# Gated two-branch decoder layer: output projection and LayerNorm once over all rows, a first stage in halves of 512 tokens, long runs for loads, kept convolution tokens

### What does this kernel compute?

```python
p = jnp.einsum('bsd,dc->bsc', x, w_in[l])
ua, va, za, xb, cb, bb, zb, ga, gb = jnp.split(p, splits, axis=-1)   # 9 x 2048 columns
ya = chunked_sgu(ua, va, ln_v_g[l], ln_v_b[l], w_s[l], b_s[l]) * jax.nn.silu(za)
yb = short_gated_conv(xb, cb, bb, conv_w[l], conv_b[l]) * jax.nn.silu(zb)
merged = (jax.nn.sigmoid(ga + b_gate_a) * jnp.einsum('bse,ed->bsd', ya, w_oa[l])
          + jax.nn.sigmoid(gb + b_gate_b) * jnp.einsum('bse,ed->bsd', yb, w_ob[l]))
out = jnp.einsum('bsd,de->bse', merged, w_out[l])
x = layer_norm(DN_ALPHA * x + out, ln_g[l], ln_b[l])

# chunked_sgu: gelu(u) * (tril(W_s,h) @ LN(gelu(v)) + b_h) in chunks of 128 tokens, 8 heads of 256
# short_gated_conv: h = cb * xb; bb * (conv_b + sum over k of conv_w[k] * h shifted by 2 - k tokens)
```

### What was edited?

The fourth stage leaves the passes and stands once behind both: the merged tile of pass 0 is stored to DRAM in bf16 while pass 0 runs, and is loaded into the memory of the second branch's result at the end; the 16 chunks run as pass 1's eight, then pass 0's eight. The first four chunks go column block by column block, the others chunk by chunk. Output weights lie in four places that come free one after another (a scratch area, the two halves of the input tile, the first branch's result) and are loaded in that order. The first stage does a head in two halves of 512 tokens. The host hands over weights and transposed input so that a load reads 16 KB in one run per partition. The last two values of the convolution input of pass 0 are kept for pass 1, which does no halo matmuls. The setup matmuls stand behind the first four projections, LayerNorm has four row tiles, and the last chunk is finished in quarters. Blocks 86 and 87 of pass 0 are issued between the quarters of the input reload for pass 1.

```diff
-    XT = view(XT_O, XT_B, BF16, "p (k t) -> p k t", k=KC)
+    XT = view(XT_O, XT_B, BF16, "p (q k t) -> p q k t", q=4, k=KC)
+    XH = view(XH_O, KC * HALO * 2, BF16, "p (k t) -> p k t", k=KC)
+
+    HC = view(HC_O, 16 * HALO * 4, F32, "p (g t) -> p g t", g=16)
     YA = view(YAB_O, YA_B, BF16, "p (k t) -> p k t", k=KC)
...
+
+    WO_OFF = [TR_O + 16384, XT_O, XT_O + KC * 1024, YAB_O]
+    WOUT = [view(WO_OFF[n], KC * 1024, BF16, "p (k c) -> p k c", k=KC) for n in range(4)]
+
+    MG0 = view(YAB_O + YA_B, YA_B, BF16, "p (k t) -> p k t", k=KC)
     MG = view(MG_O, YA_B, BF16, "p (k t) -> p k t", k=KC)
...
+
+    def x_half(k, t): return XT[:, 2 * t:2 * t + 2, k, :]
+    def x_chunk(k, c): return XT[:, c // 2, k, (c % 2) * 128:(c % 2) * 128 + 128]
+
+
+    d_chunks = [(1, c) for c in range(NCH)] + [(0, c) for c in range(NCH)]
+    d_order = [(ci, n) for n in range(4) for ci in range(4)]
+    d_order += [(ci, n) for ci in range(4, 2 * NCH) for n in range(4)]
+
+    d_place = {b: s for s, b in enumerate(d_order)}
...
-            return (pe_v, H * 8 + 8) if s % 3 == 0 else (pe_uz, H * 8 + 4 * (s % 3))
+            return (pe_v, H * 8 + 8) if s % 3 == 0 else (pe_uz, H * 8 + 4 + 2 * (s % 3))
...
+                for t in range(NTT):
+                    wv = slab(j) if t == 0 else SLABS[j % NSLAB]
+                    for c in range(4 * t, 4 * t + 4):
+                        n = H * 8 + c
+                        if h == 0 and c % 2 == 0:
+                            e.wait_ge(ld_x[c // 2], 16 * (p + 1))
+                        if h == 0 and p > 0 and c < 2:
+
+                            e.wait_ge(dve_c, p * 64)
+                        elif n >= 2:
+                            e.wait_ge(act_gv, n - 1)
+                        ins = group(ps[:, c % 2, 0:256], lambda k: x_chunk(k, c), lambda k: wv[:, k, :])
+                        ins.then_inc(pe_v, 1)
+                    if H == 0 and t == 0:
+
+                        e.wait_ge(dve_one, 1)
+                        e.wait_ge(pool_ws, 1)
+                        for half in range(2):
+                            e.matmul(ps[:, 4 + half, :], S_ONE, S_WSF2[:, half * 512:(half + 1) * 512],
+                                     start=True, stop=True).then_inc(pe_rw, 1)
+                    for kind in range(2):
+                        wu = slab(j + 1 + kind) if t == 0 else SLABS[(j + 1 + kind) % NSLAB]
+                        for dh in range(2):
+                            q = H * 8 + t * 4 + kind * 2 + dh
+                            if q >= 2:
+                                e.wait_ge(act_uz, q - 1)
+                            ins = group(half_out(2 + dh), lambda k: wu[:, k, dh * 128:(dh + 1) * 128],
+                                        lambda k: x_half(k, t))
+                            ins.then_inc(pe_uz, 1)
+                    e.wait_ge(dve_vh, H * 8 + t * 4 + 4)
+                    for dh in range(2):
+                        i = t * 2 + dh
+                        if H > 0:
+                            e.wait_ge(dve_mx, (H - 1) * 4 + i + 1)
+                        elif i < 2:
+                            e.wait_ge(dve_cc, 16)
+                        for c4 in range(4):
+                            ins = e.matmul(ps[:, 4 + i, c4 * 128:(c4 + 1) * 128],
+                                           A_VH[t * 4 + c4][:, dh * 128:(dh + 1) * 128], WSB[:, h, :],
+                                           start=True, stop=True)
+                        ins.then_inc(pe_m, 1)
 
             for jj in range(8):
...
-                        if b < 2:
+                        if b < 2 and p == 0:
...
-                            ins = group(ph, lambda k: ws[:, k, :], lambda k: XT[:, k, XOFF - HALO:XOFF])
+                            ins = group(ph, lambda k: ws[:, k, :], lambda k: XH[:, k, :])
...
-            e.wait_ge(dve_mg, (p + 1) * 32)
-            for c in range(NCH):
-                for n in range(4):
-                    m = (p * 8 + c) * 4 + n
-                    if c == 0:
-                        e.wait_ge(ld_wo[n], 16 * (p + 1))
-                    if c >= 2:
-                        e.wait_ge(dve_d, m - 7)
-                    else:
-                        e.wait_ge(dve_c, (p + 1) * 64)
-                    ins = group(ps[:, (c % 2) * 4 + n, :], lambda k: MG[:, k, c * 128:(c + 1) * 128],
-                                lambda k: WOUT[:, k, n * 512:(n + 1) * 512])
-                    ins.then_inc(pe_d, 1)
+        e.wait_ge(dve_mg, 64)
+        for s, (ci, n) in enumerate(d_order):
+            src, c = d_chunks[ci]
+            if ci == 0:
+                e.wait_ge(ld_wo[n], 16)
+            if ci == NCH and n == 0:
+                e.wait_ge(ld_mg, 16)
+            if s < 8:
+                e.wait_ge(dve_c, 128 - 8 + s + 1)
+            else:
+                e.wait_ge(dve_d, s - 7)
+            M = MG if src == 1 else MG0
+            ins = group(ps[:, s % 8, :], lambda k: M[:, k, c * 128:(c + 1) * 128], lambda k: WOUT[n][:, k, :])
+            ins.then_inc(pe_d, 1)
...
+            e.wait_ge(dve_nmr, X + 1)
+            xy = XY[X % NSLAB]
+            if X < 2 * NCH - 1:
+                e.activation(out=xy, in_=xy, func=AF.Identity, bias=STAT[:, so + 37:so + 38],
                              scale=STAT[:, so + 36:so + 37]).then_inc(act_n, 1)
+            else:
+                for n in range(4):
+                    blk = xy[:, n * 512:(n + 1) * 512]
+                    e.activation(out=blk, in_=blk, func=AF.Identity, bias=STAT[:, so + 37:so + 38],
+                                 scale=STAT[:, so + 36:so + 37]).then_inc(act_n, 1)
...
+                    if t == 0 and p == 1:
+                        if jj == 0:
+
+                            e.wait_ge(dve_ya, 64)
+                        e.wait_ge(dve_hs, 16)
+                        e.tensor_copy(out=hx[:, 0:2], in_=HC[:, g, :]).then_inc(dve_hc, 1)
...
+                        if p == 0:
+                            e.wait_ge(dve_cb, J * 4 + i + 1)
+                            e.tensor_copy(out=HC[:, g, :], in_=hx[:, 512:514]).then_inc(dve_hs, 1)
...
+        def residual(s):
+            ci, n = d_order[s]
+            so = d_base(ci)
+            blk = XY[ci % NSLAB][:, n * 512:(n + 1) * 512]
+            if n == 0:
+                e.wait_ge(ld_xy[ci % NSLAB], 16 * (ci // NSLAB + 1))
+            e.wait_ge(pe_d, s + 1)
+            e.scalar_tensor_tensor(out=blk, in0=blk, scalar=float(DN_ALPHA), in1=ps[:, s % 8, :],
+                                   op0=ALU.mult, op1=ALU.add).then_inc(dve_d, 1)
+            e.wait_ge(dve_d, s + 1)
+            e.bn_stats(out=STAT[:, so + n * 6:so + (n + 1) * 6], in_=blk).then_inc(dve_ds, 1)
...
+        last = 2 * NCH - 1
+        for s, (ci, n) in enumerate(d_order):
+            residual(s)
+            if n == 3:
+                moments(ci)
+                if ci >= 1:
+                    gain(ci - 1)
+        e.wait_ge(ld_lnb, 16)
+        for n in range(4):
+            blk = XY[last % NSLAB][:, n * 512:(n + 1) * 512]
+            e.wait_ge(act_n, last + n + 1)
+            e.tensor_tensor(out=blk, in0=blk, in1=LNG[:, n * 512:(n + 1) * 512], op=ALU.mult).then_inc(dve_g, 1)
+            if n % 2 == 1:
+                e.wait_ge(dve_g, last + n + 1)
+                e.tensor_tensor(out=blk, in0=blk, in1=LNB[:, n * 512:(n + 1) * 512],
+                                op=ALU.add).then_inc(dve_lb, 1)
 
 
...
-                        ).then_inc(ld_slab[j % NSLAB], 16)
+            e.dma_start(out=SLABS[j % NSLAB],
+                        in_=src[(col // 256) * 128:(col // 256 + 1) * 128, :].rearrange("p (k c) -> p k c", k=KC)).then_inc(ld_slab[j % NSLAB], 16)
...
+
         load_slab(0)
         load_x(0, 0)
         load_x(0, 1)
         load_slab(1)
+        load_slab(2)
         load_x(0, 2)
         load_x(0, 3)
-        load_slab(2)
...
-                e.wait_ge(dve_ve, H + 1)
-                e.tensor_tensor(out=rs_all(h), in0=ve_all(h), in1=NHALF, op=ALU.pow).then_inc(pool_rs, 1)
+                for t in range(NTT):
+                    e.wait_ge(dve_ve, H * 2 + t + 1)
+                    e.tensor_tensor(out=rs_all(h)[:, 4 * t:4 * t + 4], in0=ve_all(h)[:, 4 * t:4 * t + 4],
+                                    in1=NHALF[:, 0:4], op=ALU.pow).then_inc(pool_rs, 1)
                 load_slab(base + 3 * h + 4)
                 load_slab(base + 3 * h + 5)
-            for j in range(27, SLABS_PER_PASS):
+            for j in range(27, SLABS_PER_PASS - 2):
                 load_slab(base + j)
+                if p == 1 and j == 60:
+
+                    e.wait_ge(dve_yb, 64)
+                    load_wo(0)
             if p + 1 < NPASS:
-                e.wait_ge(pe_c, (p + 1) * 128 - 8)
                 for q in range(4):
+                    e.wait_ge(pe_c, (p + 1) * 128 - 8)
                     load_x(p + 1, q)
-            e.wait_ge(pe_c, (p + 1) * 128)
-            for n in range(4):
```

(184 more changed lines are left out.)

220 lines of the change are left out of this document (113 added, 107 removed).

### What did one profiled run look like?

One profiled execution on the slowest core, in us unless ns is written; L12 is line 12 of the kernel. 1 busy time (PEld: TensorE's weight loads), 2 busy tenths in 40 slices (PEclk: granted clock), 3 DMA queues, 4 the chain that ended last, 5 costly groups with the idle time before them and its releaser, 6 DMA issues.

```text
span 2970.1 us, 35748 instructions; the slowest of 8 cores (2948.1 to 2970.1 us)
## 1 busy us (share of the span) xinstructions
PE 2720.3 (92%) x14344; PEld 1349.7 (45%) x14596; DVE 764.4 (26%) x1380; ACT 428.7 (14%) x676; POOL 333.4 (11%) x245
## 2 busy tenths in 40 slices
PE   4999999999999999955979999999999999999476
PEld 2556644444444444422445655444444444444133
DVE  1334322232211111111623433223223111111134
ACT  0222211111110010000112222111111111011011
POOL 1011000000000000010321101000000000000014
PEclk7999999999999999987989999999999999999788
DMA  9766656667766777788376666566666666764743
GB/s 133 79 73 70 74 63 78 74 72 75 77 75 72 79 77 74 80 143 114 142 114 71 72 77 72 66 74 76 78 71 72 77 80 72 80 76 57 139 92 138
DMA packets 402066, 250.90 MB, mean 84 GB/s; under 512 B 3696, under 2 KB 397040, under 8 KB 397296
## 3 DMA queue, kind: packets, MB, share of 16 engines
q0 software_dynamic: 398592, 226.52, 63.8%
q1 hardware_dynamic: 3312, 22.09, 2.2%
HBM read 441.55 MB, written 16.78 MB: 154 GB/s over the span
## 4 chain that ended last, share of the span: by engine, by line
PE 89%; DMA 5%; issue 2%; another core or an unknown queue 1%; POOL 1%; ACT 1%; DVE 1%; POOLq 0%; ACTq 0%; DVEq 0%; SPq 0%
PE ps L173 89%; DMA arena<-w_out 3%; DMA arena<-xT 2%; POOL arena L581 1%; DMA arena<-w_in 1%; PE ps L214 0%; ACT arena L321 0%; DVE arena L433 0%; DMA arena<-wsT 0%; DVE arena L498 0%; POOL arena L540 0%; POOL arena L533 0%; DVE arena L513 0%; DVE arena L509 0%
## 5 line engine op out<-in xcount | busy, mean ns | idle before, releaser
L173 PE MATMUL ps<-arena 128*128 128x512 bf16 (+2 forms) x14084 | 2704.6, 350 | 217.8 <-DMA arena<-w_out 120.6
L173 PEld LDWEIGHTS ps<-arena 128*128 128x128 bf16 x14336 | 1333.5, 98 | 1583.1 <-issue 248.1
L533 POOL DMA_DIRECT2D arena<-w_in x144 | 166.0, 1153 | 1560.6 <-PE ps L173 1550.7
L489 DVE TENSOR_TENSOR arena<-arena,ps 128x512 f32<-128x512 f32 x128 | 88.0, 688 | 747.1 <-PE ps L173 747.1
L376 ACT ACTIVATE arena<-ps,arena 128x512 f32<-128x512 f32 x128 | 87.9, 687 | 732.8 <-PE ps L173 732.8
L427 DVE TENSOR_TENSOR arena<-arena 128x512 f32<-128x512 f32 x64 | 44.3, 692 | 339.2 <-ACT arena L336 339.2
L581 POOL TENSOR_TENSOR arena<-arena 128x2048 f32<-128x2048 f32 x16 | 76.2, 4761 | 292.2 <-DVE arena L498 292.1
L509 DVE SCALAR_TENSOR_TENSOR arena<-arena,ps 128x512 f32<-128x512 f32 x64 | 43.8, 685 | 218.7 <-PE ps L173 204.7
L364 ACT ACTIVATE arena<-ps 128x512 f32<-128x512 f32 x64 | 38.2, 597 | 387.8 <-PE ps L173 387.8
L478 DVE TENSOR_TENSOR arena<-arena 128x512 bf16<-128x512 f32 x64 | 44.3, 693 | 188.6 <-ACT arena L364 188.6
L358 ACT ACTIVATE arena<-arena 128x512 f32<-128x512 f32 x64 | 52.0, 813 | 198.2 <-DVE arena L456 198.2
(11 more groups left out here) (38 smaller groups left out, 504.1 us busy)
## 6 DMA issues: line engine op xcount, KB each, us to landing
arena<-w_in POOLq DMA_DIRECT2D x144, 1024.0 KB, 12.5
arena<-w_oa POOLq DMA_DIRECT2D x16, 1024.0 KB, 12.9
arena<-w_ob POOLq DMA_DIRECT2D x16, 1024.0 KB, 12.9
arena<-w_out POOLq DMA_DIRECT2D x8, 2048.0 KB, 55.5
arena<-xtok SPq DMA_DIRECT2D x16, 1024.0 KB, 5.8
out<-arena POOLq DMA_DIRECT2D x16, 1024.0 KB, 4.2
arena<-xT POOLq DMA_DIRECT2D x6, 1024.0 KB, 34.3
arena<-xT POOLq DMA_DIRECT2D x2, 1032.0 KB, 17.2
```

The lines of the kernel that those rows point to most:

```text
L173: ins = e.matmul(out, lhs(k), rhs(k), start=(k == 0), stop=(k == KC - 1))
L489: e.tensor_tensor(out=G, in0=G, in1=ps[:, r % 8, :], op=ALU.mult).then_inc(dve_c, 1)
L533: e.dma_start(out=SLABS[j % NSLAB], in_=src[:, col:col + 256].rearrange("(k p) c -> p k c", p=128)).then_inc(ld_slab[j % NSLAB], 16)
```

### What were the times without the change?

| what | value |
|---|---|
| time before, median of 3 runs | 3009.06 us (2983.66 to 3090.56) |
| the profiled execution's own time | 2971.65 us |
| its span on the slowest core (core 4) | 2970.1 us |
| TensorE busy | 2720.3 us (92%) |
| VectorE, ScalarE, GpSimd busy | 26%, 14%, 11% |
| chain that ended last | TensorE 89%, DMA 5% |
| halo matmuls (128x2), 1024 | 34.7 us busy |
| from the end of TensorE's last matmul to the end of the span | 23 us (2946.7 to 2970.1) |
| first matmul of the first projection | at 30.14 us |
| granted TensorE clock, mean of the core | 0.963 |

### What happened to the run time?

Run time went down by 6.8%.

The changed kernel takes 2781.4 us (median of 4 runs, lowest 2780.28; before, in the same comparison, 2996.36 us). The ratio is 0.932 with a 95% interval of 0.925 to 0.938; executions in which one die ran at a lower clock are left out of it, so it isn't the quotient of the medians. The profiled execution took 2780.94 us, with spans of 2771.4 to 2779.4 us on the eight cores; the mean granted clock of the slowest core went from 0.963 to 0.992.

What follows compares the result with a forecast made beforehand. The prediction took the kernel to be bound by TensorE, busy 92% of the span. 217 us removed less 31 added is 186, from the profiled 2971.65 us about 2786; plain runs lie slightly higher, so 2790 us, range 2745 to 2850.

Steps and rivals of the forecast that it cites:

- 217 us removed: Whole kernel: removed waits for weights and input, low clock, half the halo matmuls and part of the tail, together about 217 us.
- 31 us added: Pass boundary and first stage: 18 us idle, 8 us of low clock, perhaps 5 us for doubled hand-overs.
- the removed waits: Output weights, both passes: 120.6 us of waits go, because three of four blocks start while the gates are being multiplied.
- The low clock: Stretches after the removed waits: clock of 0.60 and 0.67 rises to 0.85 to 0.93, estimated 35 us saved over all.
- The pass boundary: Last two projection blocks of pass 0, queued behind the input reload: 18 us idle and 8 us of low clock added.
- a block behind the first LayerNorm: Projection block behind the first LayerNorm: its 17.7 us wait goes.
- The start: Transposed input: about 15 of 32.6 us of waits go, as the first half needs half the tokens and long runs land sooner.
- the tail: After the last matmul: 23 us becomes about 11, since the last chunk goes in quarters.
- the hand-overs of the half heads: First stage: halving it doubles its hand-overs between engines, perhaps 5 us added.
- The halo: Halo matmuls, 34.7 us in all: leaving out half saves 17 us.
- The large term: Waits for the output weights in both passes: 120.6 us removed.
- The rival of the forecast: Half heads: new dependencies stop TensorE 7 us in each of 32, 224 us, giving about 3010 us; slower by over 2%: 0.01.

### Why was the prediction right, and which of its terms were not?

The forecast was 2790 us, made of 217 us removed and 31 us added; the kernel came to 2781.4 us, and the span fell by 190.7 us where 186 were forecast.

**The main cause is the order of the work: TensorE no longer waits for output weights.** They cost 120.6 us of waits in two fourth stages, and the low clock behind the waits came on top; now nothing waits for them, and the fourth stage's matmuls take 221 us at clock 1.00, where the two stages took 145 and 144 us at 0.88 and 0.90. Waits and low clock (19 us, see below) are together about 140 us of the 190.7. Two runs tell it from quicker loads. The kernel before with the long runs alone took 2941.3 us, 37.5 us less than before, and still waited 97.4 us for output weights. The changed kernel with the short runs of before took 2818.4 us, 160.4 us less, and waited 2.0 us for them. (That kernel also has the kept convolution tokens and the half heads. No run takes either out; the trace prices the former at 14 us of matmuls and the shorter waits of the latter at 13 us.)

**Early loads are the smaller part of it.** The forecast put the removed waits down to loads that start while the gates are still being multiplied. It counted three such blocks; in fact all four start before the third stage ends. With all four asked for only at its end, as before, the changed kernel took 2817.1 us, 35.7 us more, with 33.0 us of waits. The rest of the saved waits, 97.4 - 33.0 = 64 us with long runs in both, comes from having the stage once and starting it column block by column block, so that the first block serves four chunks while the next one lands; no run parts these two.

**The low clock was rightly put in, but sized too large.** TensorE runs at 1.00 (2.4 GHz) while its matmuls follow one another, and the stretches with waits show means of 0.60 to 0.67, mixtures with the half rate of 1.2 GHz. The Trainium skill ("TensorE: Matmul & The Clock Gate", Part 1, "What's actually happening") tells of the same two rates, half when idle and full when busy; the trace agrees. The forecast estimated 35 us. On core 5, whose matmul records are complete, TensorE was busy 118.8 + 121.0 = 239.7 us with the two fourth stages before and 220.8 us with the same matmuls now: 19 us, and about 4 us more in the first stage of pass 1 behind them. A mean clock over a stretch with waits also counts the time in which TensorE stands idle, and there a low clock costs nothing.

**The pass boundary: its wait was sized well, its low clock too large.** The forecast took away 17.7 us for a block behind the first LayerNorm, and put in 18 us of idleness and 8 us of low clock, because two projection blocks stand behind the input reload. The new wait was 18.2 us. The half clock lasted 20.5 us, but TensorE worked in only 5.2 of them, so that it cost about 3 us. Only about half of the boundary's cost is the place in the queue: with the two blocks ahead of the reload the kernel took 2770.8 us, 10.6 us less, and two waits of 3.6 and 5.9 us stood at the start of pass 1 instead.

**The start gave more and the tail less than forecast.**

- The start was put at about 15 us (half of the first waits for the input). The stretch to the first projection and the first stage of pass 0 became 8.2 + 21.2 = 29.4 us shorter on core 5. About 20 us of it are the input: the first projection came 8.2 us earlier, and the waits for input behind it went from 13.1 to 1.0 us. With the long runs alone the two stretches were 11.6 us shorter, and with the rest of the change alone 6.8 us, so neither gives it by itself. A likely reason, not shown by itself: half heads need only half the input, and long runs bring that half sooner. The forecast also charged 5 us for the hand-overs of the half heads; there was no such cost. TensorE's waits for the first stage's GELU fell from 18.6 to 5.3 us over both passes.
- The tail was to shrink from 23 to about 11 us, since the last chunk goes in quarters. It stayed at 24.3 us (2755.1 to 2779.4). The step that failed was to count the operations of the quarters by their usual length, and nothing behind them. The second quarter's multiplication on VectorE took 4.98 us instead of 0.69, because GpSimd was adding the offset to the chunk before (4.80 us). With that addition cut to one column the two quarters took 1.28 us, VectorE was done 11 us after the last matmul, and the tail was 4.3 us shorter. Another 8.9 us lie behind VectorE's last operation: about 2.5 us until the last store has landed, and some 6 us in which the profile shows no work.

**The halo was sized about right:** 17 us forecast, and the second stage of pass 1 took 443.1 us instead of 457.4, 14.3 us less, while that of pass 0, which keeps the halo, stayed at 458. The wait of 6.0 us ahead of the halo matmuls of pass 1 went with them.

**That 186 and 190.7 us lie so close is partly luck.** The tail gave about 13 us less than forecast and the low clock about 12 less; on the other side the hand-overs gave about 18 us more, and the start, the low clock of the boundary, and the halo 3 to 5 us more each. The large term, the wait for output weights, was right in its size; of its mechanism, the early loads that the forecast named are the smaller part.

**The rival of the forecast (a stop of 7 us in each of 32 half heads) did not come:** TensorE's waits for ScalarE in the first stage, 31 of them, are 5.3 us together.

### What carries over to other kernels?

Ask first what TensorE waits for, and whether the data could be asked for earlier or the stage be run once: here the order of the work, with the kept tokens and the half heads, gave 160.4 us, and the long runs, which took over a third off the DMA share, 37.5 us. Price the low clock behind a long wait with the wait, but only for the time in which TensorE works. When a term counts operations at the tail, look at which engine works on the chunk before at that moment, and on what memory, and add what lies behind the last operation.

### What did the runs show of the hardware that was not expected?

- A VectorE operation with two operands in SBUF waited for a GpSimd operation as a whole: 4.98 us instead of 0.69 for 128x512 float32, and 0.64 us on average when GpSimd's operation was cut to one column. VectorE's operations with one operand in SBUF and one in PSUM, and its statistics of a single operand, kept their 0.69 us beside GpSimd's addition of an earlier chunk (4.52 us). In the kernel before it was GpSimd that waited: its addition took 6.54 us instead of 4.5 when VectorE's 128x2048 multiplication was already running. The Trainium skill ("SBUF — State Buffer", "SBUF: two separate sides") says that the two engines share a port pair, which a VectorE operation with two SBUF inputs or a GpSimd operation, whichever starts first, holds for its whole instruction while the other fully blocks; the trace agrees, with 4.80 us of GpSimd's addition and 4.98 us of VectorE's multiplication.
- The same 226.52 MB took 63.8% of 2970.1 us on 16 DMA engines in pieces that mostly write 512 bytes, and 40.4% of 2939.4 us in long runs: 1895 against 1187 us, 1.6 times as long. The Trainium skill ("DMA: Bandwidth & Descriptors", "Specifications") gives 512 B as the least transfer for full rate; by that row alone the short pieces would already have moved at full rate, and here the measurement decides.
- With long runs GpSimd spent 538 ns instead of 1153 on issuing one load of a projection block.
- Both kernels with long runs end later behind their last arithmetic: the changed kernel 8.9 us, with short runs 3.0; the kernel before 5.9 us, with the long runs alone 10.8. The last stores land in about the same time in each (2.6 to 2.7 us, or 4.2 to 4.3). The difference lies behind the landing of the last store: 6.5 and 5.9 us with long runs, 0.7 and 0.9 with short ones. What fills it stays open; no run here parts it.
